# Starting the last attention beside its gate projection, with constant products in each step, and spreading the convolution's norm over steps beside the heads

### What does this kernel compute?

```python
def second_block(x, ...):
    for layer in range(DEPTH):
        h = _rmsnorm(x, norm_g[layer])
        if layer % 2 == 0:
            u_val, u_gate, z_a, q_b, k_b, v_b, z_b = _split(h @ e_w_in, EVEN_SIZES)
            y_a = _conformer_conv(u_val, u_gate, ...) * jax.nn.silu(z_a)   # 31 taps, layer norm, silu
            y_b = _merge_heads(_moba_attention(q, k, v, slopes)) * jax.nn.silu(z_b)
            y = jnp.concatenate([y_a, y_b], axis=-1)
        else:
            (q_c, kc_, vc_, ks_, vs_, kw_, vw_, g_c, z_c, q_d, k_d, v_d, z_d) = _split(h @ o_w_in, ODD_SIZES)
            # compressed + selected + windowed attention, each with a sigmoid gate per head
            y_c = _merge_heads(_nsa_attention(qc, ...)) * jax.nn.silu(z_c)
            y_d = _merge_heads(_banded_attention(qd, kd, vd, ..., sinks)) * jax.nn.silu(z_d)
            y = jnp.concatenate([y_c, y_d], axis=-1)
        x = x + y @ w_out[layer]
    return x
```

### What was edited?

The heads "c" enter the queue behind "d" and one empty step, and "ozc" takes five steps in a chunk. Seven of the twenty steps of "c" then stand beside "ozc", and thirteen behind it. Each turn of a unit of "c" is preceded by three products of constants (`pe_busy`: 128x128 ones with the 128x128 identity, into a spare bank that nobody reads). The closing of a pair of heads waits for the gate. In the first layer the convolution's norm joins the heads "b" from the start of "ezb", which takes two steps in a chunk instead of one. Its work is cut into more steps, written out with the same operations, its squares go to another tile, and the square root's table is no longer loaded ahead by hand.

```diff
             def turn(x):
                 ps = pe_open(e, ("ht", u))
+                if kind == "c":
+                    pe_busy(e, 3)
                 e.wait_ge(s["hd_share"], u + 1)
...
+                    if kind == "c":
+                        e.wait_ge(s["z_silu"], 5)
                     e.wait_ge(s["hd_mix"], x["u"] + 1)
...
         def pe_conformer(e):
...
             bank.give(("mean", 4))
-            pe_layer_norm(e, 4, SIG, TC)
+            yield
+            yield
+            yield
+            for c in range(4):
+                pe_squares(e, CONV_RMS, c, ZS[:, c, :], TC)
+            yield
+            yield
+            pe_spread(e, CONV_RMS, TC)
             yield from idle(6)

         def act_conformer(e):
-            act_layer_norm(e, 4, TC, 512, CY, SIG, MUB[:], RSB[:, 0:TC])
+            yield
+            e.wait_ge(s["mean_pe"], 5)
+            empties(e.activation(MUB[:], held(("mean", 4))[:, 0:TC], ACT.Copy, scale=1.0 / 512), ("mean", 4))
+            yield
+            for c in range(4):
+                e.wait_ge(s["ln_centre"], sum(LN_N[:4]) + c + 1)
+                act_square(e, CONV_RMS, c, ZS[:, c, :], CY[:, c, :])
+            yield
+            yield
+            act_sqrt(e, CONV_RMS, TC)
+            yield
+            yield
+            act_spread(e, CONV_RMS, TC, RSB[:, 0:TC])
             yield
...
         def dve_conformer(e):
-            dve_layer_norm(e, 4, TC, 512, CY, MUB[:])
+            yield
+            wait_emptied(e, ("mean", 4))
+            for c in range(4):
+                e.tensor_tensor(CY[:, c, :], CY[:, c, :], MUB[:], ALU.subtract).then_inc(s["ln_centre"], 1)
+            yield
+            yield
+            yield
+            dve_root(e, CONV_RMS, 512, TC)
+            yield
             yield
...
             pe_fm(e, "eza", w, 8, cols(1024, 4), hb_hi, hb_lo, TC, beside=4)
-            pe_side.queue.append(pe_heads(e, "b"))
-            pe_fm(e, "ezb", w, 8, cols(3072, 4), hb_hi, hb_lo, TC, beside=1)
-            pe_side.queue[-1:] = [both(pe_side.queue[-1], pe_conformer(e))]
+            pe_side.queue.append(both(pe_heads(e, "b"), pe_conformer(e)))
+            pe_fm(e, "ezb", w, 8, cols(3072, 4), hb_hi, hb_lo, TC, beside=2)
             pe_side.flush()
...
-            pe_side.queue.append(both(pe_heads(e, "d"), pe_compressed_scores(e)))
+            pe_side.queue += [both(pe_heads(e, "d"), pe_compressed_scores(e)), idle(1), pe_heads(e, "c")]
             pe_fm(e, "ozd", w, 8, cols(2584, 4), hb_hi, hb_lo, TC, beside=2)
-            pe_fm(e, "ozc", w, 8, cols(1304, 4), hb_hi, hb_lo, TC, beside=3)
-            pe_side.flush()
-            pe_side.queue.append(pe_heads(e, "c"))
+            pe_fm(e, "ozc", w, 8, cols(1304, 4), hb_hi, hb_lo, TC, beside=5)
             pe_side.flush()
```

More of the change, by code:

```diff
@@ L2098, in act_conformer @@
                 act_layer_norm_out(e, 4, c, CY, CY, lambda c: pc("a_ln_b_2", c), lambda c: pc("a_ln_g_2", c))
-                if c % 2:
-                    yield
+            yield
             e.wait_ge(s["ln_out"], sum(LN_N))
             act_sigmoid(e, 2, CY, SIG)
+            yield
             yield
@@ L2394, in act_second @@
             act_sigmoid(e, 0, ZA, SIG, ("eza", 3))
-            act_side.queue.append(act_heads(e, "b"))
-            act_fm(e, "ezb", C4, lambda m, ps: copies(e, "ezb", lambda m: ZB[:, m, :])(m, ps[:, 0:TC]), beside=1)
+            act_side.queue.append(both(act_heads(e, "b"), act_conformer(e)))
+            act_fm(e, "ezb", C4, lambda m, ps: copies(e, "ezb", lambda m: ZB[:, m, :])(m, ps[:, 0:TC]), beside=2)
             act_sigmoid(e, 1, ZB, SIG, ("ezb", 3))
-            act_side.queue[-1:] = [both(act_side.queue[-1], act_conformer(e))]
             act_side.flush()
@@ L2430, in act_second @@
             act_side.flush()
-            act_side.queue.append(both(act_heads(e, "d"), act_compressed_scores(e)))
+            act_side.queue += [both(act_heads(e, "d"), act_compressed_scores(e)), idle(1), act_heads(e, "c")]
             act_fm(e, "ozd", C4, lambda m, ps: copies(e, "ozd", lambda m: ZD[:, m, :])(m, ps[:, 0:TC]), beside=2)
             act_sigmoid(e, 3, ZD, ZS, ("ozd", 3))
-            act_fm(e, "ozc", C4, lambda m, ps: copies(e, "ozc", lambda m: ZC[:, m, :])(m, ps[:, 0:TC]), beside=3)
-            act_side.flush()
+            act_fm(e, "ozc", C4, lambda m, ps: copies(e, "ozc", lambda m: ZC[:, m, :])(m, ps[:, 0:TC]), beside=5)
             act_sigmoid(e, 4, ZC, ZS, ("ozc", 3))
-            act_side.queue.append(act_heads(e, "c"))
             act_side.flush()
@@ L2461, in dve_second @@
             dve_silu(e, 0, ZA, SIG)
-            dve_side.queue.append(dve_heads(e, "b"))
-            dve_fm(e, "ezb", C4, None, beside=1)
+            dve_side.finish_along()
+            dve_side.queue.append(both(dve_heads(e, "b"), dve_conformer(e)))
+            dve_fm(e, "ezb", C4, None, beside=2)
             dve_silu(e, 1, ZB, SIG)
-            dve_side.finish_along()
-            dve_side.queue[-1:] = [both(dve_side.queue[-1], dve_conformer(e))]
             dve_side.flush()
@@ L2484, in dve_second @@
             dve_side.flush()
-            dve_side.queue.append(both(dve_heads(e, "d"), dve_compressed_scores(e)))
+            dve_side.queue += [both(dve_heads(e, "d"), dve_compressed_scores(e)), idle(1), dve_heads(e, "c")]
             dve_fm(e, "ozd", C4, None, beside=2)
             dve_silu(e, 3, ZD, ZS)
-            dve_fm(e, "ozc", C4, None, beside=3)
-            dve_side.flush()
+            dve_fm(e, "ozc", C4, None, beside=5)
             dve_silu(e, 4, ZC, ZS)
-            dve_side.queue.append(dve_heads(e, "c"))
             dve_side.flush()
```

### What does the profiler show before the change?

The page is one execution under the profiler, slowest core; times in us unless marked ns, Lnnn a source line. Parts: engine busy times, 40 slices in busy tenths (PEclk is TensorE's granted clock), DMA queues, the critical chain, the costliest instruction groups (busy, mean ns, idle before and its releaser), DMA issues.

```text
span 2240.5 us, 30393 instructions
## 1 busy us (share of the span) xinstructions
PE 2071.9 (92%) x12539; PEld 1746.3 (78%) x12539; DVE 1094.0 (49%) x1746; ACT 917.8 (41%) x1503; POOL 92.4 (4%) x157
## 2 busy tenths in 40 slices
PE   5999999999998878999999999999999996798889
PEld 4788899977886666778888887847899885587747
DVE  4426322235335784254444225344765478555652
ACT  4335322344333443153333114444654442754653
POOL 4200000000000100010000001000000000000000
PEclk8999999999999998999999999999999998799967
DMA  8433333335554423313332331212566643154201
GB/s 239 146 121 96 113 123 123 115 103 157 153 160 144 139 82 97 86 57 96 102 94 82 102 99 37 74 51 76 146 184 176 195 133 90 43 124 114 85 10 38
DMA packets 397225, 246.74 MB, mean 110 GB/s; under 512 B 28199, under 2 KB 393237, under 8 KB 397088
## 3 DMA queue, kind: packets, MB, share of 16 engines
q1 hardware_dynamic: 390672, 228.46, 35.2%
q0 software_dynamic: 6096, 16.14, 2.1%
q10 hardware_dynamic: 320, 0.20, 0.0%
HBM read 239.50 MB, written 5.24 MB: 109 GB/s over the span
## 4 chain that ended last, share of the span: by engine, by line
PE 79%; DVE 11%; ACT 5%; DMA 3%; issue 2%; POOL 0%; SPq 0%; DVEq 0%; ACTq 0%; POOLq 0%
PE bank L398 18%; PE bank L399 17%; PE bank L400 17%; PE bank L453 4%; PE bank L454 3%; PE bank L455 3%; DVE t L1793 2%; DVE t L365 2%; DMA t<-in_ada_w 2%; PE bank L1084 1%; PE bank L570 1%; PE bank L571 1%; PE bank L966 1%; PE bank L1939 1%; DVE t L1848 1%
## 5 line engine op out<-in xcount | busy, mean ns | idle before, releaser
L398 PE MATMUL bank<-t,t 128*128 128x512 f32 (+1 forms) x2308 | 807.5, 350 | 26.2 <-DVE t L621 12.2
L399 PE MATMUL bank<-t,t 128*128 128x512 f32 (+1 forms) x2308 | 787.7, 341 | 0.0
L400 PE MATMUL bank<-t,t 128*128 128x512 f32 (+1 forms) x2308 | 787.4, 341 | 0.0
L365 DVE TENSOR_TENSOR t<-t,t 128x1024 fp32r<-128x1024 f32 (+3 forms) x454 | 524.7, 1174 | 536.6 <-ACT t L356 536.4
L356 ACT ACTIVATE t<-t 128x1024 fp32r<-128x1024 f32 (+3 forms) x454 | 458.6, 1017 | 581.6 <-PE bank L400 389.3
L398 PEld LDWEIGHTS bank<-t,t 128*128 128x128 f32 x2308 | 442.7, 192 | 93.9 <-issue 34.8
L399 PEld LDWEIGHTS bank<-t,t 128*128 128x128 f32 x2308 | 443.4, 192 | 49.4 <-issue 2.9
L400 PEld LDWEIGHTS bank<-t,t 128*128 128x128 f32 x2308 | 442.7, 192 | 48.5
L453 PE MATMUL bank<-t,t 128*128 128x256 f32 (+1 forms) x672 | 194.0, 289 | 7.6 <-DVE t L712 3.6
L454 PE MATMUL bank<-t,t 128*128 128x256 f32 (+1 forms) x672 | 191.7, 285 | 0.0
L455 PE MATMUL bank<-t,t 128*128 128x256 f32 (+1 forms) x672 | 191.6, 285 | 0.0
(11 more groups left out here) (304 smaller groups left out, 1838.9 us busy)
## 6 DMA issues: line engine op xcount, KB each, us to landing
t<-in_ada_w SPq DMA_DIRECT2D x96, 512.0 KB, 5.0
t<-in_ffn_w_in SPq DMA_DIRECT2D x88, 512.0 KB, 3.9
t<-in_m_w_v SPq DMA_DIRECT2D x32, 512.0 KB, 3.5
t<-in_m_w_qk SPq DMA_DIRECT2D x32, 512.0 KB, 4.0
t<-in_ffn_w_out SPq DMA_DIRECT2D x32, 512.0 KB, 4.2
t<-in_e_w_in SPq DMA_DIRECT2D x28, 512.0 KB, 3.8
t<-in_o_w_in SPq DMA_DIRECT2D x18, 512.0 KB, 3.9
t<-in_m_w_og SPq DMA_DIRECT2D x16, 512.0 KB, 4.6
```

Source lines behind the costliest of these rows:

```text
L365: e.tensor_tensor(wlo[n % SPLIT][:, 0:m], raw[n % RAW][:, 0:m], whi[n % SPLIT][:, 0:m].bitcast(F32), ALU.subtract).then_inc(s["w_split"], 1)
L398: e.matmul(o, wh[:, k, :], hi(kk), start=kk == 0, stop=False, skip_group_check=True)
L399: e.matmul(o, wh[:, k, :], lo(kk), start=False, stop=False, skip_group_check=True)
L400: t = e.matmul(o, wl[:, k, :], hi(kk), start=False, stop=kk == K - 1, skip_group_check=True)
```

### How long did it take before?

| | |
|---|---|
| median of 3 runs | 2230.21 us |
| profiled execution | 2242.3 us |
| its span | 2240.5 us |
| PE busy | 2071.9 us (92%) |
| DVE busy | 1094.0 us (49%) |
| ACT busy | 917.8 us (41%) |
| chain that ended last | PE 79%, DVE 11%, ACT 5%, DMA 3%, issue 2% |

### Faster or slower?

Run time went down by 0.77%.

The change took the kernel from 2231.14 us (median of 4 runs) to 2214.05 us (median of 4): a ratio of 0.9923, with a 95% interval of 0.9901 to 0.9944, or about 17 us less.

A forecast was written before the change was run, and what follows sets the result against it. The last attention was taken as bound by TensorE at half clock, then at full clock by a VectorE and ScalarE loop. Gains of 14 us there and 5 us from the convolution's norm, together 19 us, gave 2211 us, range 2194 to 2236.

The forecast's parts named there:

- the clock would stay up through the sigmoid of the gate: Last attention behind its gate projection: TensorE stays at clock 1.00 instead of 0.50, so sixteen units gain 1.1 us each.
- a busy share: Last attention: constant products make TensorE busy some 85% of a step, above the 79% that held clock 1.00 beside the projection.
- The gain of the heads' stage: Last attention, heads "c": 17 us from sixteen faster units, less about 3 us for a more crowded projection: 14 us.
- 3.3 us for a step: Last attention at full clock: VectorE's maximum, ScalarE's exponential and VectorE's division bind, 3.3 us a step instead of 4.4.
- 0.65 us for three products: Each unit of the last attention at full clock: 2.2 + 0.65 = 2.85 us of TensorE work fits under 3.3 us.
- sixteen units: All units of the last attention: 4.4 - 3.3 = 1.1 us gained each, 17 us together.
- 3 us for a more crowded projection: Last gate projection, with seven of the twenty attention steps beside it: about 3 us lost from the 17 us gain.
- The convolution's norm: First layer, norm begun four steps earlier beside the projection before it: 5 us back, TensorE having been busy 4.26 of 13 us.
- The strongest way to the other side: Clock falls at the gate's sigmoid; about twelve units pay 1.3 us each, 15 us against 12 saved: 2238 us; slower 0.14.

### Why was the prediction right?

The forecast was 2211 us; the median is 2214.05 us, 17 us below the kernel before where 19 were forecast.

- **Main cause: the constant products keep TensorE at its full clock while the last attention runs alone.** In the kernel before, that attention ran at a granted clock of 0.50 with TensorE busy 40 of 40 us, a step in 4.40 us. After the change the clock is 1.00 and a step takes 3.12 us. With the products taken out and all else kept, the clock fell to 0.50 at the gate's sigmoid and the kernel took 2225.26 us. With the products in and the attention put back behind its gate projection, the kernel took 2216.02 us, a ratio of 0.9923 (0.9900 to 0.9946), which cannot be told from that of the whole change (0.9901 to 0.9944). The Trainium skill, page "TensorE: Matmul & The Clock Gate", section "Part 1: The HAM clock gate", puts it as "the default state is throttled, and activity releases the throttle". The trace agrees where the clock falls after TensorE has been idle (0.00 us busy from 2132 to 2136 us with the attention put back) and comes back with the products. Busy time in the trace was not enough by itself: 40 of 40 us at 0.50. What in the products brought the clock back, their size, their number or that they are not transposes, no run here separates.
- **That the clock would stay up through the sigmoid of the gate** was the step on which the forecast stood, and it held, though not by the reason given. Behind the sigmoid TensorE was busy only 1.66, 1.17 and 1.37 us of three successive 2 us windows, the products among them, and the clock stayed at 1.00. Without the products it was 0.73, 0.89 and 0.92 us, and the clock fell within the first two. The forecast's reason was a busy share: some 85% of a step with the products, above the 79% at which the clock had held beside the projection. But the clock held here at 4.20 of 6 us, 70%, and in the kernel before it stayed at 0.50 at 100%. So the busy share does not explain it.
- **The gain of the heads' stage was forecast at 14 us and measured at 14.95 us** (101.64 us before and 86.69 after, from the sigmoid of the first gate to the last projection), but two terms inside it were off. The forecast took 3.3 us for a step, bound by a loop of VectorE and ScalarE, and 0.65 us for three products, off the chain. The step measured 3.12 us, the products 0.86 us, and they lie on the chain, with TensorE busy 20 of 20 us. The price came from a product with 128x64 weights, 0.43 us at half clock; the 128x128 constant products took 1.58 / 3 = 0.53 us there. The loop measured 3.05 us a step beside the projection in the run without products; if it takes as long alone, the two limits almost coincide and the products cost some 0.07 us a step, an estimate from these two figures. That 14 us came out so near is in part luck: sixteen units at 4.40 - 3.12 = 1.28 us each would be 20.5 us and not 17, and 5.5 us of that were lost, not 3.
- **The forecast took off 3 us for a more crowded projection, and the runs do not bear that out.** With the attention put back behind its projection, uncrowded, 20.5 - 13.8 = 6.7 us were lost against the same count. Next to that run, the seven steps lengthened the stage of the gate projection from 28.59 to 47.27 us and shortened the stage behind it from 59.22 to 39.42 us, so moving them gained 1.1 us. TensorE shows why: it was idle 8.1 us of the two stages with the overlap and 8.0 us without. Beside the projection it has the projection's products and the constants to do as well, is itself on the chain, and a step takes 3.85 us. Without the constant products the overlap was worth more: with them taken out the two stages took 95.55 us, 6.1 us less than before.
- **A term was left out:** after the change the last projection begins at the full clock, and takes 28.53 us instead of 30.56. That is 2.0 us, which the run without products did not have (30.57 us).
- **The convolution's norm was forecast at 5 us and measured at 3.35 us.** The size was off: the gate projection beside it grew. From the last spreading of the heads' norm to the gate's sigmoid it takes 26.13 us instead of 22.94, while the rest up to the next projection fell from 38.81 to 32.27 us. Alone the norm's change measured 2231.20 us, a ratio of 0.9988 (0.9974 to 1.0002), too little to tell from no change in times; the 3.35 us is the trace's number, the same within 0.02 us in all four kernels that have the new norm.

The strongest way to the other side was a clock that falls at the sigmoid and products that are then paid at half rate, 2238 us. With the attention behind its projection the clock did fall there, to 0.50, but with the products it came back to 1.00, one set of three on the chain was paid at the full half-clock price (1.58 us) and not twelve, and the kernel took 2216.02 us. So that danger was priced too high.

### What carries over to other kernels?

Where a stretch shows TensorE busy all the time at half clock, ask first what it would take at the full clock and which loop of the other engines then binds: constant products that about fit under that loop made a step 1.28 us shorter here, though they stand on the chain themselves. Two changes with the same aim do not add up: moving the attention beside the projection gave 6.1 us without the products and 1.1 us with them, and the products 13.8 us without the move and 8.9 us with it. Compare stages between two events of the chain, not whole profiled executions, which differed by 8 us where nothing had been changed.

### What did the runs show of the hardware?

- A TensorE that the trace shows busy 40 of 40 us with products on half of the array's rows or columns or less (64x128, 128x64 and 15x64 weights) and transposes stayed at a granted clock of 0.50 for the whole stretch. With three 128x128 constant products in each step and the attention behind its projection, the clock was 0.50 from 2136 to 2144 us, 1.00 from 2146 us, and stayed at 1.00 to the end.
- Three such products, of 128 columns each, took 1.58 us of the chain at half clock and 0.86 us at the full one; the transposes beside them 0.83 and 0.33 us.
- The same stages in different executions agree within 0.02 us (28.58, 28.58 and 28.59 us from one gate's sigmoid to the next in the three kernels without the overlap), while the norm's stage begins at 1899.24 us in one execution and at 1892.33 us in another, behind the same code.
